# Input norms among the attention tiles, gates over eight steps, the last output projection among the next input projections, and some transfers on GpSimd's queue

**Profile.** The page is one execution under the profiler, slowest core; times in us unless marked ns, Lnnn a source line. Parts: engine busy times, 40 slices in busy tenths (PEclk is TensorE's granted clock), DMA queues, the critical chain, the costliest instruction groups (busy, mean ns, idle before and its releaser), DMA issues.

```text
span 1932.1 us, 26510 instructions; the slowest of 8 cores (1922.0 to 1932.1 us)
## 1 busy us (share of the span) xinstructions
PE 1658.6 (86%) x8503; PEld 756.9 (39%) x8503; DVE 855.9 (44%) x1433; ACT 960.4 (50%) x1883; POOL 29.8 (2%) x61
## 2 busy tenths in 40 slices
PE   4648779969998979667899998899899999999997
PEld 2223323424343533233354443444344444444443
DVE  2444645624454245434244542455244544445313
ACT  4448546654454454343464544544545545445343
POOL 1000000100000000010000000000000000000000
PEclk9869889979999999878899999999999999999999
DMA  8752399975534264354353343533445243533541
GB/s 263 215 197 70 118 305 274 277 242 164 176 129 163 99 181 157 120 164 140 128 181 141 110 153 109 184 143 120 144 168 201 99 175 131 199 108 135 200 153 66
DMA packets 77767, 314.08 MB, mean 163 GB/s; under 512 B 7584, under 2 KB 29088, under 8 KB 53024
## 3 DMA queue, kind: packets, MB, share of 16 engines
q1 hardware_dynamic: 77632, 312.39, 48.9%
HBM read 265.17 MB, written 49.15 MB: 163 GB/s over the span
## 4 chain that ended last, share of the span: by engine, by line
PE 63%; DVE 11%; ACT 11%; DMA 8%; issue 6%; DVEq 0%; POOL 0%; ACTq 0%; SPq 0%; POOLq 0%
PE pb L604 27%; PE pb L1112 20%; PE pb L941 6%; DMA M<-wall 4%; ACT s_junk L575 3%; DMA s_xt<-x 2%; PE pb L858 2%; PE pb L611 2%; DVE U L722 2%; DVE U L815 2%; PE pb L832 2%; ACT s_rl L1094 2%; PE pb L859 1%; DMA M<-st 1%; DVE XR L1116 1%
## 5 line engine op out<-in xcount | busy, mean ns | idle before, releaser
L1112 PE MATMUL pb<-s_wr,s_aT 128*128 128x512 bf16 x2048 | 492.8, 390 | 38.1 <-ACT s_aT L1097 21.3
L604 PE MATMUL pb<-s_hnT,s_wr 128*128 128x512 bf16 x2048 | 489.5, 389 | 6.9 <-DVE s_hnT L595 4.6
L1116 DVE TENSOR_TENSOR XR<-pb,XR 128x512 f32<-128x512 f32 x256 | 174.8, 688 | 306.1 <-PE pb L1112 301.7
L1112 PEld LDWEIGHTS pb<-s_wr,s_aT 128*128 128x128 bf16 x2048 | 197.0, 100 | 288.7 <-issue 88.1
L604 PEld LDWEIGHTS pb<-s_hnT,s_wr 128*128 128x128 bf16 x2048 | 196.2, 100 | 244.5 <-issue 45.8
L604 PE MATMUL pb<-s_xnT,s_wr 128*128 128x512 bf16 x1088 | 262.2, 398 | 30.2 <-DVE s_wr L381 13.8
L1094 ACT ACTIVATE s_rl<-pb 128x512 bf16<-128x512 f32 (+1 forms) x288 | 159.7, 554 | 206.9 <-PE pb L604 201.0
L604 PEld LDWEIGHTS pb<-s_xnT,s_wr 128*128 128x128 bf16 x1088 | 108.2, 101 | 168.4 <-issue 58.3
L1097 ACT ACTIVATE s_aT<-s_rl 128x512 bf16<-128x512 bf16 x256 | 161.2, 630 | 23.7 <-ACT s_rl L1094 0.4
L836 ACT ACTIVATE U<-pb 128x512 bf16<-128x512 f32 x128 | 75.4, 589 | 133.8 <-PE pb L832 133.6
L941 PE MATMUL pb<-s_wr,s_omT 128*128 128x512 bf16 x512 | 124.2, 386 | 3.6 <-DVE s_omT L823 3.6
(11 more groups left out here) (193 smaller groups left out, 1471.6 us busy)
## 6 DMA issues: line engine op xcount, KB each, us to landing
s_wr<-wbf SPq DMA_DIRECT2D x168, 1024.0 KB, 6.0
M<-wall SPq DMA_DIRECT2D x96, 512.0 KB, 9.0
wbf<-s_wr SPq DMA_DIRECT2D x24, 1024.0 KB, 10.1
XR<-x SPq DMA_DIRECT2D x32, 512.0 KB, 7.4
y<-XR SPq DMA_DIRECT2D x32, 512.0 KB, 3.1
s_xt<-x SPq DMA_DIRECT2D x24, 512.0 KB, 9.7
M<-st SPq DMA_DIRECT2D x16, 256.0 KB, 3.4
ss<-M SPq DMA_DIRECT2D x16, 256.0 KB, 3.7
```

Of the source, the lines that this page charges most:

```text
L604: P.op("pe", [lambda e, k=k: e.matmul(bk[0:ncols, 0:TB], lhsT=W[:, k, col0:col0 + ncols], rhs=srcT[:, k, 0:TB], start=(k == 0), stop=(k == ...
L1112: P.op("pe", [lambda e, f=f, B=B, j=j, W=W, bk=bk: e.matmul(bk[:, :], lhsT=B.aT[:, f, j * 128:(j + 1) * 128], rhs=W[:, f, :], start=(f == ...
L1116: P.op("dve", lambda e, nh=nh, bk=bk, xs_=xs_: e.tensor_tensor(out=xs_[:, nh * 512:(nh + 1) * 512], in0=bk[:, :], in1=xs_[:, nh * 512:(nh ...
```

**Old kernel.**

| what | us |
|---|---|
| time, median of 3 runs (1929.72 to 1936.83) | 1933.6 |
| the profiled execution: its time; span of its slowest core (8 cores: 1922.0 to 1932.1) | 1933.16; 1932.1 |
| busy in the span: TensorE / ScalarE / VectorE / GpSimd | 1658.6 / 960.4 / 855.9 / 29.8 |
| TensorE busy in 0 to 420 us (weights are cast, start of the pipeline) | 294.2 |
| TensorE busy in 740 to 820 us; granted clock | 63.0 of 80; 0.93 |
| TensorE's idle before the norms' transposes (L593), behind VectorE, in 420 to 1000 us; in 1000 to 1800 us | 18.0; 9.1 |
| TensorE's idle before the values' and keys' projection (L611), behind the query eviction (L666), in the same stretches | 4.8; 9.7 |
| chain of work that ended last: share of TensorE / VectorE / ScalarE / DMA / issue | 63% / 11% / 11% / 8% / 6% |
| state load and state store (256 KB each), median from issue to landing | 3.4; 3.7 |

**Reference program.**

```python
def _layer(h, ...):                       # D_MODEL 1024, D_FF 4096
    xn = _rmsnorm(h, ln_mix)
    zq, zf, zi, zg, sq, sk, sv = _split(xn @ w_in)      # 1024 x 2816
    o_hg, S_new = _hgrn2(zq, zf, zi, zg, lb, hg_norm, S0)
    q = sq.reshape(...); k = sk.reshape(...); v = sv.reshape(...)
    o_swa = _swa_prompt(q, k, v, sinks)   # or _swa_sample over cached k, v
    h = h + jnp.concatenate([o_hg, o_swa], axis=-1) @ w_out
    u = _rmsnorm(h, ln_mlp) @ w_up
    h = h + jnp.square(jax.nn.relu(u)) @ w_down
    return h, S_new, k_buf, v_buf

def _hgrn2(zq, zf, zi, zg, lb, g_norm, S0):             # 4 heads of 128 x 128
    q = silu(zq); f = lb + (1 - lb) * sigmoid(zf); k = (1 - lb) * sigmoid(-zf)
    o, S = _gla_chunked(q, k, zi, log(f), S0)           # S = f * S + k v^T, o = S^T q
    return _rmsnorm(o, g_norm) * silu(zg), S
# hp, *_ = _layer(x_prompt, S0 = 0);  hs, *_ = _layer(x_sample, state_hgrn, caches)
# y = _rmsnorm(h, ln_final) for both
```

**Patch.**

- The input norms of a group are no longer at the front of `head_steps`: `xnorm_steps` does them one tile at a time, drawn twice per attention tile by `back_steps`.
- The gates, four per group, are emitted at every second step of the query and value projections instead of before each step of the query projection (with the sample riding, eight gates).
- The output projection and MLP norm of a group's last tile (and of the sample's) are collected in `tails` and emitted between the steps of the next head; within a group each tile's output projection is emitted between steps 2, 3 and 4 of the next tile.
- In the sample's recurrence four state buffers replace two plus two for the results; the new state is formed in place, loads are issued three sequences ahead, the cast of a state moves from GpSimd to ScalarE, and each sequence has two steps of weight 1.2 instead of one.
- Loads of x (but for the first two groups), of states and caches, and stores of y and of states are issued from GpSimd's queue. The lead of the MLP at a group's start is five steps instead of one.

```diff
 W_WAIT = 3.0
+W_SEQ = 1.2
 PACE = 1.04
-LEAD = 1
+LEAD = 5
 RIDE = 3
 
 class Buf:
...
-    def dma(self, out, in_, reads=(), writes=(), sem=None):
-        e = self.E["sp"]
+    def dma(self, out, in_, reads=(), writes=(), sem=None, q="sp"):
+        e = self.E[q]
+        sem = sem + "_" + q
...
-        T.S0 = [sc.take([512], F32) for _ in range(2)]
-        T.Sn, T.SnT = [], []
-        for _ in range(2):
-            bufs, ap = sc.take([4, 128], F32, lambda a: [a[:, h, :] for h in range(4)])
-            T.Sn.append(bufs)
-            T.SnT.append(ap)
+        T.S0 = [sc.take([512], F32) for _ in range(4)]
         T.S0b = [sc.take([512], BF16) for _ in range(2)]
...
-    xtv = {}
-
-    def xt_load(n, slots):
+    def xt_load(n):
         b_ = xt[n % 2]
-        P.dma(b_.ap, x_d[n * 128:(n + 1) * 128, :], writes=[b_], sem="xt%d" % (n % 2))
-        slots[n % G] = b_
+        P.dma(b_.ap, x_d[n * 128:(n + 1) * 128, :], writes=[b_], sem="xt%d" % (n % 2), q="pool")
+        return b_
+
+    def xnorm_steps(B, src, nxt):
+        for j in range(B.TB // 128):
+            xb = norm_pre(src[j])
+            yield W_WAIT
+            norm_post(xb, B.xnT, j)
+            nxt(j)
+            yield W_OUT
 
     def head_steps(parts):
-        xbs = []
-        for B, tiles, slots in parts:
-            for j in range(B.TB // 128):
-                xbs.append((norm_pre(slots[j]), B, j))
-                if slots is xtv and tiles[j] + 2 <= tiles[-1]:
-                    yield W_OUT
-                    xt_load(tiles[j] + 2, slots)
-                if len(xbs) > 1:
-                    yield W_OUT
-                    xb, Bx, jx = xbs.pop(0)
-                    norm_post(xb, Bx.xnT, jx)
-                    yield W_OUT
-        yield W_OUT
-        xb, Bx, jx = xbs.pop(0)
-        norm_post(xb, Bx.xnT, jx)
-        yield W_DENSE
+        todo = [(h, B) for h in range(4) for B, _, _ in parts]
+
+        def next_gates():
+            for _ in parts:
+                if todo:
+                    h, B = todo.pop(0)
+                    gate(B, h)
+
...
-                gate(B, g)
                 bk = fm_mm(W, g * 128, B.xnT, B.TB)
                 P.op("dve", lambda e, g=g, bk=bk, B=B: e.tensor_copy(out=B.qsT[:, g, :], in_=bk[:, 0:B.TB]), reads=[bk],
                      writes=[B.qsT])
                 pfree(bk)
+                if B is parts[0][0] and g in (1, 3):
+                    next_gates()
...
-    def back_steps(parts):
+    def back_steps(parts, xn, tails):
         pend = []
 
         def post():
-            if pend:
-                xb0, hn0, j0 = pend.pop(0)
-                norm_post(xb0, hn0, j0)
+            xb0, hn0, j0 = pend.pop(0)
+            norm_post(xb0, hn0, j0)
 
         def out_tile(B, slot, hn, j):
             if not hold:
                 hold.extend([w_use(6), w_use(7)])
             for nh in range(2):
                 out_mm(B, hold[nh][0], nh, j, slot)
-                if nh == 0:
-                    post()
                 yield W_OUT
             pend.append((norm_pre(slot), hn, j))
 
         hold = []
         B, tiles, slots, hn = parts[0]
-        prev = iter(())
         for j, n in enumerate(tiles):
+            prev = out_tile(B, slots[j - 1], hn, j - 1) if j > 0 else iter(())
             for i, w in enumerate(p3_tile_steps(B, j, n)):
-                if i == 1 and n >= 2 * G:
-                    slots[j] = load_x(n)
+                if i == 1:
+                    next(xn, None)
+                    if n >= 2 * G:
+                        slots[j] = load_x(n)
                 yield w
-                if j > 0 and i in (2, 5):
-                    if i == 2:
-                        prev = out_tile(B, slots[j - 1], hn, j - 1)
+                if i in (2, 3, 4):
                     w = next(prev, None)
                     if w is not None:
                         yield w
-            for w in prev:
-                yield w
+                if i == 6:
+                    next(xn, None)
+            if pend:
+                post()
             if n == NT - 1:
                 for h in range(4):
                     final_toks.append(P.dma(sp_d[h], S[h].ap, reads=[S[h]], sem="spo"))
@@ -921,20 +918,18 @@
         if len(parts) > 1:
             for w in sample_steps(parts[1][0]):
                 yield w
-            for w in out_tile(B, slots[last], hn, last):
-                yield w
-            Bs, _, sl, hs = parts[1]
-            for w in out_tile(Bs, sl[0], hs, 0):
-                yield w
-        else:
-            yield W_WAIT
-            for w in out_tile(B, slots[last], hn, last):
-                yield w
-        for _, u in hold:
-            w_release(u)
-        while pend:
-            yield W_WAIT
-            post()
+
+        def tail():
+            for Bx, _, sl, hx in parts:
+                for w in out_tile(Bx, sl[len(sl) - 1], hx, len(sl) - 1):
+                    yield w
+            for _, u in hold:
+                w_release(u)
+            while pend:
+                yield W_WAIT
+                post()
+
+        tails.append(tail())
...
-            k32, v32 = T.S0[0], T.S0[1]
+            k32, v32 = T.S0[2 * (c4 % 2)], T.S0[2 * (c4 % 2) + 1]
...
-            P.op("pool", lambda e: e.tensor_copy(out=s0b[:, :], in_=s0[:, :]), reads=[s0], writes=[s0b])
+            P.op("act", lambda e: e.copy(out=s0b[:, :], in_=s0[:, :]), reads=[s0], writes=[s0b])
...
-                P.op("dve", lambda e, h=h, hs=hs, dc=dc: e.scalar_tensor_tensor(out=sn[h][:, :], in0=s0[:, hs], scalar=dc,
+                P.op("dve", lambda e, h=h, hs=hs, dc=dc: e.scalar_tensor_tensor(out=s0[:, hs], in0=s0[:, hs], scalar=dc,
                                                                                 in1=K.Pd[h][:, :], op0=ALU.mult,
                                                                                 op1=ALU.add),
-                     reads=[s0, K.Pd[h], T.dec], writes=[sn[h]])
+                     reads=[K.Pd[h], T.dec], writes=[s0])
             pfree(bkP)
-            if seq + 2 < 16:
-                load(seq + 2)
-            final_toks.append(P.dma(ss_d[seq].rearrange("h d v -> d h v"), T.SnT[seq % 2], reads=sn,
-                                    sem="sn%d" % (seq % 2)))
-
-        for seq in range(2):
+            final_toks.append(P.dma(ss_d[seq].rearrange("h d v -> d h v"), s0.ap.rearrange("p (h v) -> p h v", h=4),
+                                    reads=[s0], sem="sn%d" % (seq % 4), q="pool"))
+            if 0 < seq < 13:
+                load(seq + 3)
+
+        for seq in range(4):
             load(seq)
...
+            yield W_SEQ
             stage_b(seq, bkP)
-            yield W_ATT
+            yield W_SEQ
...
         def head(g):
             BB = A if g == 1 else B
-            parts = [(BB, gtiles(g), xs[g] if g < 2 else xtv)]
+            parts = [(BB, gtiles(g), None)]
             if g == RIDE:
-                P.dma(T.xs.ap, xs_d, writes=[T.xs], sem="xsm")
+                parts.append((T, [NT], None))
+            return head_steps(parts)
+
+        def xnorms(g):
+            t0 = g * G
+            src = [xt_load(t0), xt_load(t0 + 1)]
+            if g == RIDE:
+                P.dma(T.xs.ap, xs_d, writes=[T.xs], sem="xsm", q="pool")
                 sample_masks(T)
-                parts.append((T, [NT], [T.xs]))
-            return head_steps(parts)
-
-        def back(g):
+
+            def nxt(j):
+                if j + 2 < G:
+                    src.append(xt_load(t0 + j + 2))
+
+            gen = xnorm_steps(B, src, nxt)
+            return chain(gen, xnorm_steps(T, [T.xs], lambda j: None)) if g == RIDE else gen
+
+        def back(g, xn, tails):
             BB = A if g == 1 else B
             parts = [(BB, gtiles(g), xs[g], hnTs[g % 2])]
             if g == RIDE:
                 parts.append((T, [NT], [T.xs], T.hnT))
-                final_toks.append(P.dma(ks_d[:, 0:120, :], ck_d[:, 8:128, :], sem="kvc"))
-                final_toks.append(P.dma(vs_d[:, 0:120, :], cv_d[:, 8:128, :], sem="kvc"))
-            return back_steps(parts)
-
-        def later(fn, g):
-            for w in fn(g):
+                final_toks.append(P.dma(ks_d[:, 0:120, :], ck_d[:, 8:128, :], sem="kvc", q="pool"))
+                final_toks.append(P.dma(vs_d[:, 0:120, :], cv_d[:, 8:128, :], sem="kvc", q="pool"))
+            return back_steps(parts, xn, tails)
+
+        def second(g):
+            if g + 1 >= NG:
+                return
+            xn = xnorms(g + 2) if g + 2 < NG else iter(())
+            tails = []
+            for w in back(g + 1, xn, tails):
                 yield w
-
-        def ahead(g):
-            for n in gtiles(g)[0:2]:
-                xt_load(n, xtv)
-            yield W_ATT
-
-        def second(g):
-            if g + 1 < NG:
-                if g + 2 < NG:
-                    for w in ahead(g + 2):
-                        yield w
-                for w in later(back, g + 1):
```

(60 more changed lines are left out.)

**Estimate beforehand.** Behind the start TensorE's queue was taken to bound the kernel, so only its idle time could be won. Terms of 20 + 8 + 15 + 8 = 51 us, counted as 45, gave 1888 us, range 1856 to 1922 us.

**Outcome.** Slower: a run takes 3.4% more time than it did.

The changed kernel took 1999.72 us (median of 4 runs, 1995.22 to 2004.13) against 1933.95 us before: 3.4% slower, ratio 1.0342 with a 95% interval of 1.031 to 1.0373.

The account below looks back on a forecast made before the run.

Parts of the forecast that it names:

- It adds hardly any arithmetic: TensorE over the whole kernel: same matmuls and norms, only 16 state casts moved to ScalarE, so only idle time changes.
- the sum: Expected savings over the whole kernel, 20 + 8 + 15 + 8 = 51 us, counted as 45 us.
- Four buffers and earlier loads: Sample stage: loads three steps ahead take some 20 of the 26.9 us the state matmul waited for the cast.
- 8 us of clock: Sample stage, 820 to 900 us: fewer gaps bring TensorE's granted clock back from 0.78, counted as 8 us.
- The 12.1 us for the cached keys: Sample stage: this wait stays, since GpSimd still issues each load behind its own casts.
- Norms among the attention tiles: Head's beginning: norms a tile at a time between attention steps save 15 us of TensorE's 47.9 us wait.
- gates spread out: Query projection: TensorE's 14.5 us wait for the query eviction behind the gates loses 8 us.
- The strongest way to a slower kernel: GpSimd's in-order queue: state loads behind stores awaiting VectorE, each 1.5 us late; 15 to 20 us lost, 1950 us, chance 0.12.
- the same fear: GpSimd's in-order queue: each x load, like each state step, lands 1.5 us late; 15 to 20 us lost altogether, chance 0.12.

**Why the prediction was wrong.**

The prediction was 1888 us, within 1856 to 1922 us; measured were 1999.7 us. The main cause is the sample's state transfers on GpSimd's queue. There the next transfer was issued only 3.6 us after a state load and 3.0 us after a state store (256 KB in 512 rows of 512 bytes), against 0.6 to 0.7 us after a load of x and 0.4 us after a state load on SyncE's queue; so a sequence took 7.0 us instead of 4.1 and the stage with them 334.9 us instead of 290.6. With the state and cache transfers alone put back on SyncE's queue the changed kernel took 1955.4 us, 44 us less; with the state loads and stores alone moved to GpSimd's queue, the kernel before became slower by 2.42% (2.04 to 2.79), and its 16 sequences took 102.0 us instead of 60.9.

- *"It adds hardly any arithmetic", and no term of the sum for issuing.* This is the step that failed. TensorE's work did stay (8503 weight loads in each trace), but the sum priced the queue at nothing. The page before showed how long a state load took from issue to landing (3.4 us), and only from SyncE's queue; it had no row for an issue from GpSimd. The landing time didn't grow (3.3 us); what changed is how soon the next transfer could be issued.
- *Four buffers and earlier loads take 20 of the 26.9 us that the state matmul waited, and 8 us of clock come back.* The other way round: the wait rose to 47.7 us, because 16 loads and 16 stores at 3.6 and 3.0 us take some 106 us in one queue, whatever the buffers. With the states on SyncE's queue the same buffers and steps brought the wait down to 15.6 us and the 16 sequences from 60.9 to 58.5 us, and the clock did come back: the granted clock from the first to the last state matmul was 0.94, against 0.76 before and 0.70 in the changed kernel. (The 12.1 us for the cached keys stayed, as forecast, at 10.8 us, but not because GpSimd issued their loads behind its casts: with these loads on SyncE's queue they were 11.8 us.) Even so the stage took 294.0 us, 3 more than before. The trace shows a new wait in it, which the sum did not have: an input norm, now between attention steps, waited 8.7 us on ScalarE for its x tile, and the recurrence's instructions stood behind it, so that TensorE waited 11.0 us for one of them (6.0 to 11.2 on the eight cores, 0.9 before). That is as much as the cast's wait lost. No run removed this wait alone. With the states on SyncE's queue:

```profile
748.56 1.06 ACT L572 ACTIVATE s_junk<-s_xt 128x1024 bf16<-128x1024 f32 x1 [8.71 <-DMA s_xt<-x]
...
754.44 0.59 PE L756 MATMUL pb<-U,s_onesm 128*128 128x512 bf16 x1 [10.97 <-ACT U L751]
```

- *Norms among the attention tiles save 15 us, gates spread out 8 us.* The waits went as forecast: TensorE's wait for the input norm's result fell from 47.9 to 21.0 us, of which 19.5 lie in the first 500 us (behind them it fell from 27.1 to 1.5 us), and the 14.5 us behind the query eviction left the list of waits. Time came of it in one stage only (group 3, 238.5 to 229.2 us); groups 4 to 6 took 573.1 us before and 572.7 us with the states put back. Other waits grew: the attention's value matmul waited 44.0 us for its masked scores, against 19.6, and all matmuls together 31.2 us behind VectorE's last product of an attention tile, against 17.1. That the saved waits turned into these is argued, not tested.
- *The strongest way to a slower kernel: GpSimd's queue in order, 1.5 us lost per step, 1950 us.* The engine and the stage were named, the mechanism and the size were not: loads did not mainly stand behind stores that wait for VectorE, but mostly behind the transfer issued before them (the trace puts 63.4 us of GpSimd's pauses between state transfers down to no wait that it shows), which made a sequence 2.9 us longer. The time that this story gave, 1950 us, was 50 us short. Its sum was also too low by its own terms: 16 steps of 1.5 us are 24 us before any load of x, not 15 to 20.
- *x and y on GpSimd's queue* were part of the same fear, and in the new order they were worth 38 us: with every transfer on SyncE's queue it took 1993.9 us. TensorE then waited 29.6 us for weights, against 9.2 with only the states there, and 41.5 us against 15.1 behind ScalarE's squares of the MLP, while ScalarE's input norms waited 37.2 us against 10.9 for loads of x. In the old order the move to GpSimd's queue cost 0.58%, though SyncE's queue stood behind stores of y about as long there (359.0 us against 349.4). So what makes weights and x urgent lies in the new order; which of its steps does was not isolated.

What stays open: of the 66 us, some 20 are left when the states are put back. By stages 22 us are lost in the first 500 us (start 241.4 against 233.9 us, MLP of group 0 258.4 against 243.8) and 3 beside the recurrence, and 9 are won in group 3. In the first 500 us TensorE then waits 57 us for casts of weights, against 29 before. A lead of one step instead of five took 3 us off that MLP in a kernel with all transfers on SyncE, and casts emitted twice as often took the waits down to 39 us while the kernel became slower; neither is shown to be the cause by itself.

The Trainium skill ("DMA: Bandwidth & Descriptors", section "SWDGE vs HWDGE vs iDMA") gives the rule "transpose or plain → SP/ACT (HWDGE); accumulate, cast, or anything irregular → GpSimd (SWDGE)". For the states the traces agree: 104.3 us on GpSimd's queue, 58.5 us on SyncE's. For x and y they agree in the old order (0.58% slower on GpSimd's queue) and don't in the new one, where GpSimd's queue was 38 us better.

**What to carry to other kernels.**

Before a transfer moves to another queue, price the time from its issue to the next issue there, not only the time to landing, and take the price from a transfer with the same rows: here, on GpSimd's queue, 0.6 to 0.7 us with rows of 4 KB, 3.0 to 3.6 us with rows of 512 bytes, which on SyncE's queue took 0.4 to 0.5 us. Split a change of queues by kind of transfer: here one half cost 44 us and the other saved 38, and undoing both at once moved the time by 6 us and would have hidden the cause. And a wait that leaves the list is not time won, unless the stage that held it becomes shorter: an operation moved between others brings its own wait along, here that of a norm for its x tile, and holds up what stands behind it.

**What had not been expected of the hardware.**

GpSimd counted as idle for 2.3 to 2.9 us after most issues of a state transfer (put down to "issue", 40.4 + 23.0 us in the stage), with its own busy time at 0.75 us each: the page's 5% of GpSimd busy doesn't show that its queue set the pace for 100 us. The engine was free meanwhile: in the kernel before with its states on GpSimd, a cast of 0.62 us ran right behind a store's issue, and the next load still came 3.0 us after the store.

The trace's landing times show more. On GpSimd's queue nearly every state transfer had landed 0.30 us before the next one was issued, the slow ones too (31 of 32 in the changed kernel, 30 of 31 in the kernel before with its states there, on the slowest core; 30 or more on every core). They went one at a time, although the program has none of the first four state loads wait for another. On SyncE's queue, in the kernel before, 14 of the 16 loads were followed by the next issue after 0.4 us and landed 2.9 to 7.0 us after their own. And a load of x on GpSimd's queue was followed after 0.6 to 0.7 us by the next issue, long before it landed. Medians from issue to landing beside the recurrence of the changed kernel:

```profile
M<-st POOLq DMA_DIRECT2D x16, 256.0 KB, 3.3
ss<-M POOLq DMA_DIRECT2D x16, 256.0 KB, 2.7
...
s_xt<-x POOLq DMA_DIRECT2D x4, 512.0 KB, 14.2
```

So a state transfer there either holds back the next until it has landed, or takes as long to be issued as to land; the runs don't separate the two. Whether it is the number of rows that makes the difference, or something else that states have and x does not, was not tried by itself.
